# Four projections of an RWKV-7 layer as split fp32r products, with a new front and the residual kept in device memory

## The edit

The tiles k3 to k7, all of r, v2 to v7 and all of wo become split products; k0 to k2 and v0 to v1 stay float32 ("whole tiles") and run first, together. The weights' high parts are made by ScalarE, the low parts by GpSimd (by VectorE for k); the inputs' high parts by ScalarE, the low parts by VectorE (by GpSimd for v). High parts go to `ring_hi`, low parts to `ring_lo`, memory that other stages use later. The first norm no longer scales rows and transposes them again: its row factors are spread by one small matmul a group and multiplied to `x` in the channel layout. `x` is stored to device memory and read back before it is added to; its place serves as scratch in between. The squares for the key norms are taken by ScalarE as each key tile is read, the head sums follow the key projection, and the norm is multiplied in where the unit key is formed, so that the two products a `kt` at the end go.

```diff
+        in_hi = hidsplit[0]
+        in_lo = {"k": hsplit[1], "r": hsplit[1], "v": hsplit[0], "wo": hidsplit[1]}
+FIRST = {"k": 3, "r": 0, "v": 2, "wo": 0}
...
         @block.sync
...
+            eng.wait_ge(sm["tile_read"], TB["xin"] + 10)
+            load(a_x, x[:], sm["x_out"])
+            weights("k", a["rwkv_wk"][0], range(RING + 3), first=RING)
+            eng.wait_ge(sm["x_out"], 16)
+            eng.wait_ge(sm["xm_ready"], KT)
...
-            weights("k", a["rwkv_wk"][0], range(KT), first=RING)
+            weights("k", a["rwkv_wk"][0], range(KT), first=RING + 3)
...
+            load(x[:], a_x, sm["x_in"])
...
         @block.tensor
...
+            pe.wait_ge(sm["row_rstd"], 2)
+            for t, groups in ((TB["rstd"], range(4)), (TB["rstd"] + 1, (4,))):
+                begin(t)
+                for g in groups:
+                    k = P if g < 4 else DEC
+                    o = tset(t) + P * (g % 4)
+                    ins = pe.matmul(ps[:, o:o + k], ssq[0:k, g:g + 1].to_broadcast([k, P]), ident[0:k, 0:k], start=True, stop=True)
+                ins.then_inc(sm["tile_full"], 1)
-            for g in range(5):
-                k = P if g < 4 else DEC
-                pe.wait_ge(sm["rows_scaled"], g + 1)
-                for q in range(2):
-                    transposes(TB["hin"] + 2 * g + q, [xrows[0:k, g, (4 * q + i) * P:(4 * q + i + 1) * P] for i in range(4)])
...
+            PASSES = ((0, 0), (0, 1), (1, 0))
+            def in_parts(name, j, kt):
+                w = WB[name] + j
+                s = tset(WTILE[w])
+                lhs, rhs = (ring_hi[:, w % RING, kt, :], ring_lo[:, w % RING, kt, :]), (in_hi[:, kt, :], in_lo[name][:, kt, :])
+                for n, (u, v) in enumerate(PASSES):
+                    for z in range(2):
+                        ins = pe.matmul(ps[:, s + 512 * z:s + 512 * z + HALF], lhs[u], rhs[v][:, HALF * z:HALF * z + HALF],
+                                        start=kt == 0 and n == 0, stop=kt == KT - 1 and n == len(PASSES) - 1)
+                return ins
+            def split_tiles(name, at, each=None):
+                for j in range(FIRST[name], KT):
+                    w = WB[name] + j
+                    begin(WTILE[w])
+                    if name == "k":
+                        pe.wait_ge(sm["kw_lo"], j - FIRST[name] + 1)
+                    else:
+                        pe.wait_ge(sm["pw_lo"], PW[w] + 1)
+                    for kt in range(KT):
+                        if at is not None and j == FIRST[name]:
+                            pe.wait_ge(sm["in_lo"], at + kt + 1)
+                        ins = in_parts(name, j, kt)
+                    ins.then_inc(sm["tile_full"], 1)
+                    if each:
+                        each(j)
...
-            gemm("k", bufA, None, first=RING)
+            whole_tiles("k", bufA, 0)
+            split_tiles("k", 0)
+            head_sums(TB["kks"], squares)
...
-            gemm("r", bufA, (sm["xm_ready"], 4 * KT))
-            gemm("v", bufB, (sm["xm_ready"], 5 * KT))
-            spread(KT - 2)
+            spread(0)
...
+            split_tiles("r", KT, between)
+            whole_tiles("v", h, 5 * KT)
+            split_tiles("v", 2 * KT)
...
             pe.wait_ge(sm["z_done"], NCH + 1)
-            gemm("wo", yg, None)
+            pe.wait_ge(sm["yg_lo"], KT + 1)
+            split_tiles("wo", None)
...
         @block.scalar
...
-                f(xrows[0:k, g, :], xrows[0:k, g, :], ACT.Copy, scale=ssq[0:k, g:g + 1]).then_inc(sm["rows_scaled"], 1)
+            freed(f(rrow[:, 0:SEQ], bank2(TB["rstd"], SEQ), ACT.Copy))
+            def p_hi(w):
+                act.wait_ge(w_in[w % RING], 16 * (w // RING + 1))
+                if w >= RING:
+                    act.wait_ge(sm["tile_full"], WTILE[w - RING] + 1)
+                f(ring_hi[:, w % RING], ring[:, w % RING], ACT.Copy).then_inc(sm["pw_hi"], 1)
+            def input_high(src, m, kt):
+                act.wait_ge(sm["xm_ready"], m * KT + kt + 1)
+                f(in_hi[:, kt, :], src[:, kt, :], ACT.Copy).then_inc(sm["in_hi"], 1)
...
             for n in range(KT):
+                take(TB["k"] + n)
+                f(two(squares[n]), wide(TB["k"] + n), ACT.Square, scale=pcol("rwkv_k_k", n)).then_inc(sm["prep_sq"], 1)
                 wide_copies(kb[:, n, :], TB["k"] + n)
+                if n == FIRST["k"] - 1:
+                    p_hi(RING)
+                    p_hi(RING + 1)
+                elif n >= FIRST["k"]:
+                    p_hi(n + LOOK)
+            take(TB["kks"])
+            freed(f(two(kn), wide(TB["kks"]), ACT.Sqrt))
+            for kt in range(KT):
+                input_high(bufA, 4, kt)
...
+            act.wait_ge(sm["z_done"], NCH + 1)
+            f(in_hi[:, :, SEQ:T], yg[:, :, SEQ:T], ACT.Copy).then_inc(sm["yg_hi"], 1)
...
         @block.vector
...
+            def normed(kt):
+                seq(v.scalar_tensor_tensor(h[:, kt, :], x[:, kt, :], gain(0, kt), rrow, ALU.mult, ALU.mult))
+                after()
             for kt in range(KT):
+                normed(kt)
+                deltas_x(kt)
+                after()
                 mix(bufA, 2, kt)
+                if kt >= 2:
+                    key_low(kt - 2)
+            key_weight_low(3)
+            key_low(6)
+            mixes(1, range(2))
+            key_low(7)
...
...
-                v.tensor_scalar(kkb[:, kt, :], kb[:, kt, :], pcol("rwkv_k_k", kt), None, ALU.mult).then_inc(sm["prep_s"], 1)
+                v.scalar_tensor_tensor(kkb[:, kt, :], kb[:, kt, :], pcol("rwkv_k_k", kt), rinv[kt], ALU.mult, ALU.mult).then_inc(sm["prep_s"], 1)
...
-                seq(v.tensor_tensor(kkb[:, kt, :], kkb[:, kt, :], rinv[kt], ALU.mult))
-                v.tensor_tensor(ag[:, kt, :], ag[:, kt, :], rinv[kt], ALU.mult).then_inc(sm["unit_done"], 1)
...
+            dve.wait_ge(sm["yg_hi"], KT + 1)
+            v.tensor_tensor(in_lo["wo"][:, :, SEQ:T], yg[:, :, SEQ:T], in_hi[:, :, SEQ:T].bitcast(F32), ALU.subtract).then_inc(sm["yg_lo"], 1)
...
         @block.gpsimd
...
+            def p_lo(w):
+                pool.wait_ge(sm["pw_hi"], PW[w] + KT - FIRST["k"] + 1)
+                p.tensor_tensor(ring_lo[:, w % RING], ring[:, w % RING], ring_hi[:, w % RING].bitcast(F32), ALU.subtract).then_inc(sm["pw_lo"], 1)
```

More of the change, by code:

```diff
@@ L173 @@
 RING = 4
-VTILES = [TB["v"] + j for j in range(3)] + [TB["v3"] + j for j in range(2)] + [TB[f"v{j}"] for j in (5, 6, 7)]
-RTILES = [TB["rlo"] + 3 * j for j in range(KT - 2)] + [TB["r6"] + j for j in range(2)]
-LTILES = [TB["lo2"] + 2 * j for j in range(2)] + [TB["rlo"] + 3 * j + 1 for j in range(KT - 2)]
+VTILES = [TB["v"] + j for j in range(KT)]
+RTILES = [TB[f"q{j}"] for j in range(KT - 2)] + [TB["r6"] + j for j in range(2)]
+LTILES = [TB["lo2"] + 2 * j for j in range(2)] + [TB[f"q{j}"] + 1 for j in range(KT - 2)]
+KKTILES = {0: TB["kk0"], 2: TB["q0"] + 3, 4: TB["q2"] + 3, 6: TB["q4"] + 3}
 WTILE = [VTILES[j] if n == "v" else RTILES[j] if n == "r" else TB[n] + j for n, m in WSEQ for j in range(m)]
+FIRST = {"k": 3, "r": 0, "v": 2, "wo": 0}
+PARTED = [WB[n] + j for n in FIRST for j in range(FIRST[n], KT)]
+PW = {w: i - KT + FIRST["k"] for i, w in enumerate(PARTED)}
 RAW = 2 + SEQ + DB * (2 + DS)
@@ L231, in build @@
         scrap = sb("scrap", [P, 12])
+        x = sb("x", [P, KT, T])
+        ring_hi = rounded("ring_hi", [P, RING, KT, P])
         with nc.sbuf_tensor("arena", [P, A_RING + RING * KT * P], F32) as arena:
             pass
-        hsplit = rounded("hsplit", [P, 2, KT, T])
-        hidsplit = rounded("hidsplit", [P, 2, KT, T])
+        hsplit = [rounded(f"hsplit{u}", [P, KT, T]) for u in range(2)]
+        hidsplit = [rounded(f"hidsplit{u}", [P, KT, T]) for u in range(2)]
         wsplit = rounded("wsplit", [P, 4, 2, KT, P])
+        sb("between", [P, A_RING - A_WSPLIT - 8 * KT * P])
+        ring_lo = rounded("ring_lo", [P, RING, KT, P])
         ring = arena[:, A_RING:A_RING + RING * KT * P].rearrange("p (s k n) -> p s k n", s=RING, n=P)
@@ L298, in build @@
         STATE_BANKS = (1024, 1536, 2560, 3072, 3584)
-        kn = ost[:, 256:256 + T]
-        sel = arena[:, A_H:A_H + 2 * P].rearrange("p (r c) -> p r c", c=P)
-        rinv = [h[:, k + 2, :] if k + 2 < KT else tmp[:, k + 2 - KT, :] for k in range(KT)]
+        kn = x[:, 4, :]
+        sel = x_flat[:, 5 * T:5 * T + 2 * P].rearrange("p (r c) -> p r c", c=P)
+        rinv = [x[:, k % 4, :] for k in range(KT)]
         yg = yb
@@ L604, in head_sums @@
                             ins = pe.matmul(ps[32 * q:32 * q + 32, o:o + HALF], con[:, C_HSUM + 30 - 2 * r:C_HSUM + 62 - 2 * r],
-                                            src[:, 4 * r + q, HALF * z:HALF * z + HALF], start=r == 0, stop=r == 1)
+                                            src[4 * r + q][:, HALF * z:HALF * z + HALF], start=r == 0, stop=r == 1)
                 ins.then_inc(sm["tile_full"], 1)
             def spread(k0):
-                t = TB[f"kk{k0}"]
+                t = KKTILES[k0]
```

(150 more changed lines are left out.)

105 lines of the change are left out of this document (45 added, 60 removed).

## The program it belongs to

```python
h = _rmsnorm(x, p['norm_gain'][i, 0])
xx = xprev - h                                     # token shift
xr, xw, xk, xv, xa, xg = (h + xx * mix[m] for m in range(6))
r = xr @ wr
w_log = -softplus(-(w0 + tanh(xw @ w1) @ w2)) - 0.5
k = xk @ wk
v = xv @ wv
a = sigmoid(a0 + (xa @ a1) @ a2)
g = sigmoid(xg @ g1) @ g2
kk = heads(k * k_k)
kk = kk / maximum(sqrt(sum(kk * kk, axis=-1)), 1e-12)
k = k * (1 + (a - 1) * k_a)
y, s_new = _wkv7_scan(s0, r, decay, k, v, -kk, kk * a)
out = ((groupnorm(y) + bonus) * g) @ wo
x = x + _rmsnorm(out, p['norm_gain'][i, 1])        # then the ConvFFN on _rmsnorm(x)
```

## Baseline

| | |
|---|---|
| time, median of 3 runs | 1866.53 us (1865.02 to 1868.31) |
| the profiled execution's own time | 1869.41 us |
| its span | 1867.6 us |
| PE busy | 1768.5 us (95%) |
| PE weight loads busy | 1599.2 us (86%) |
| VectorE (DVE) busy | 1064.2 us (57%) |
| ScalarE (ACT) busy | 627.5 us (34%) |
| GpSimd (POOL) busy | 572.2 us (31%) |
| chain of waits, by engine | PE 86%, DVE 9%, ACT 2% |
| chain of waits, by line | L930 (split products) 46%, L548 (float32 products) 19%, L713 (recurrence) 13%, L644 4% |

### Its profile

How to read it: one execution, slowest core, us unless ns; L and a number is a source line. 1 busy time by engine, 2 the same in 40 slices (tenths; PEclk the granted TensorE clock), 3 DMA queues, 4 the chain that set the end, 5 groups by cost and what they waited for, 6 DMA issues and landing times.

```text
span 1867.6 us, 43685 instructions
## 1 busy us (share of the span) xinstructions
PE 1768.5 (95%) x18719; PEld 1599.2 (86%) x18719; DVE 1064.2 (57%) x1733; ACT 627.5 (34%) x1075; POOL 572.2 (31%) x527
## 2 busy tenths in 40 slices
PE   6999998999999989999999998999797999999998
PEld 5777778898887769999999996775597999999998
DVE  6248426556555138845637346999417883736625
ACT  2037221222223134534324233102444542423323
POOL 0000000211113034654544444002044554544533
PEclk8999999999998999999999998999898999999999
DMA  6211200000001411233232231213011323223222
GB/s 165 79 35 57 75 1 15 4 15 15 4 15 48 103 58 57 84 97 90 68 92 79 86 88 50 78 42 94 6 54 34 91 78 103 73 87 90 68 74 77
DMA packets 228846, 117.89 MB, mean 63 GB/s; under 512 B 26337, under 2 KB 226489, under 8 KB 228537
## 3 DMA queue, kind: packets, MB, share of 16 engines
q1 hardware_dynamic: 227291, 115.01, 21.8%
q10 hardware_dynamic: 1390, 0.44, 0.1%
HBM read 109.48 MB, written 6.67 MB: 62 GB/s over the span
## 4 chain that ended last, share of the span: by engine, by line
PE 86%; DVE 9%; ACT 2%; issue 1%; DMA 1%; ACTq 1%; SPq 0%; DVEq 0%
PE ps L930 46%; PE ps L548 19%; PE ps L713 13%; PE ps L644 4%; PE ps L1087 2%; DVE arena L1815 1%; DVE x L1620 1%; DVE arena L1817 1%; PE ps L1097 1%; DVE hsplit L1624 1%; DVE tmp L1594 1%; DVE arena L1821 1%; PE ps L559 1%; ACT hsplit L1163 1%; PE ps L689 0%
## 5 line engine op out<-in xcount | busy, mean ns | idle before, releaser
L930 PE MATMUL ps<-hsplit,wsplit 128*128 128x288 f32 x4608 | 626.4, 298 | 30.8 <-DVE hsplit L1624 22.8
L930 PEld LDWEIGHTS ps<-hsplit,wsplit 128*128 128x128 f32 x4608 | 623.7, 191 | 32.5 <-issue 23.3
L2192 POOL TENSOR_TENSOR wsplit<-arena,wsplit 128x1024 fp32r<-128x1024 f32 (+2 forms) x152 | 335.0, 2206 | 351.8 <-ACT wsplit L1380 351.4
L548 PE MATMUL ps<-arena 128*128 128x288 f32 x1344 | 329.8, 407 | 2.3 <-DMA arena<-rwkv_wk 1.6
L548 PEld LDWEIGHTS ps<-arena 128*128 128x128 f32 x1344 | 254.2, 190 | 76.7 <-ACT arena L1211 4.3
L713 PE MATMUL ps<-arena 64*64 64x64 f32 (+2 forms) x7008 | 267.2, 229 | 23.0 <-DVE arena L1815 13.6
L930 PE MATMUL ps<-hidsplit,wsplit 128*128 128x288 f32 x2112 | 284.5, 296 | 1.8 <-DVE hidsplit L2013 1.8
L930 PEld LDWEIGHTS ps<-hidsplit,wsplit 128*128 128x128 f32 x2112 | 282.1, 189 | 2.3 <-DVE hidsplit L2013 2.3
L713 PEld LDWEIGHTS ps<-arena 64*64 64x64 f32 x7008 | 238.7, 137 | 43.3 <-DVE arena L1815 18.8
L1380 ACT ACTIVATE wsplit<-arena 128x1024 fp32r<-128x1024 f32 (+2 forms) x152 | 143.4, 944 | 272.2 <-PE ps L930 250.5
L1998 DVE SCALAR_TENSOR_TENSOR arena<-arena,par 128x512 f32<-128x512 f32 x176 | 151.8, 863 | 18.6 <-ACT arena L1482 6.9
(11 more groups left out here) (234 smaller groups left out, 1695.8 us busy)
## 6 DMA issues: line engine op xcount, KB each, us to landing
arena<-ffn_w_in SPq DMA_DIRECT2D x88, 512.0 KB, 3.9
arena<-ffn_w_out SPq DMA_DIRECT2D x48, 384.0 KB, 3.4
arena<-conv_w_in SPq DMA_DIRECT2D x16, 512.0 KB, 4.0
arena<-rwkv_wk SPq DMA_DIRECT2D x8, 512.0 KB, 7.4
arena<-rwkv_wr SPq DMA_DIRECT2D x8, 512.0 KB, 4.2
arena<-rwkv_wv SPq DMA_DIRECT2D x8, 512.0 KB, 3.9
arena<-rwkv_wo SPq DMA_DIRECT2D x8, 512.0 KB, 5.0
arena<-ffn_w_out SPq DMA_DIRECT2D x16, 256.0 KB, 2.8
```

The costliest lines, as they stand in the source:

```text
L548: ins = pe.matmul(ps[0:m, o:o + HALF], lhs, rhs[:, HALF * z:HALF * z + HALF], start=st, stop=sp)
L930: ins = pe.matmul(ps[:, s + 512 * z:s + 512 * z + HALF], lhs(u, i), rhs[:, v, j, HALF * z:HALF * z + HALF], start=i == 0 and n == 0, stop= ...
L2192: p.tensor_tensor(wsplit[:, at % 4, 1, 0:nf], ring[:, at % 2, 0:nf], wsplit[:, at % 4, 0, 0:nf].bitcast(F32), ALU.subtract)\
```

## On the chip

Change in run time: -1.5%.

| | before | after |
|---|---|---|
| time, median | 1866.3 us (1865.02 to 1868.31) | 1839.63 us (1836.71 to 1840.02) |
| the profiled execution's own time | 1869.41 us | 1839.4 us |
| its span | 1867.6 us | 1837.6 us |
| PE busy | 1768.5 us | 1733.3 us |
| DVE busy | 1064.2 us | 1115.6 us |

The ratio of the times is 0.9852, with a 95% interval of 0.9838 to 0.9866: the kernel is 27 us faster. The time lies 17 us above the forecast, just inside the upper edge of the forecast range.

A forecast was written before the change was run, and what follows sets the result against it. TensorE was taken to set the pace through the four projections. Savings of 16 us (front and keys), 12 (r), 9 (v) and 12 (output projection) made 49, less 1, 2 and 3 left 43: 1823 us, range 1812 to 1840.

The forecast's parts named there:

- Front and keys: Start through key projection: shorter front and cheaper split key tiles save 16 us, 7.5 of it from the cheaper tiles.
- the 1 us of waiting that was set aside: After the key projection: 1 us lost to the wait on the last key square in front of the head sums.
- the prediction let VectorE pace the whole tiles: Three whole key tiles: VectorE sets the pace at 3.4 us for each of 8 rows, ending at about 48 us.
- r, 12 us forecast: Receptance projection: eight split tiles save 1.5 us each, 12 us.
- v, 9 us forecast: Value projection: six split tiles save 1.5 us each, 9 us.
- which have room there: Split projections: the splitting goes to ScalarE, VectorE and GpSimd, claimed to have room for it.
- The output projection, 12 us forecast: Output projection: eight split tiles at 6.3 us instead of 7.8 save 1.5 us each, 12 us.
- The tail in front of it: Before the output projection: splitting the tail of the gated output costs 2 us.
- The rival of the prediction: Receptance and value stretch: saturated ScalarE and VectorE cost TensorE 42 us, time about 1875 us; chance of slower 0.03.
- 3 us were set aside for waits on low parts: Split products: 3 us taken off the saving for TensorE's waits on low parts.

## Review

### Why the prediction was right in direction and 16 us too large

The main cause of the 27 us is the new front (the first norm multiplied in the channel layout, without a second set of transposes) with the split keys: a kernel with these, the key norms and the residual in device memory, but with r, v and the output projection in float32, was 16.8 us faster than before (ratio 0.9910). The split r tiles added about 8.5 us and the split v tiles nothing. The split output projection saved 8.7 us, of which 7.3 went again in front of it. That makes 16.8 + 8.5 + 0 + 8.7 - 7.3 = 26.7 us, where the forecast counted 43.

**Front and keys, 16 us forecast, 16.8 measured: the number right, a part of the mechanism not.** The first key product was put at about 22 us and started at 21.25; the end of the keys was put near 81 us and came at 79.6; the low-rank products started 15.4 us earlier, with the key's head sums (2.1 us) already done and without the 1 us of waiting that was set aside for these. But the prediction let VectorE pace the whole tiles, at 3.4 us a row, to end at about 48 us. VectorE's row took 3.24 us, and yet TensorE set the pace: 5.9 us for its first row at the lower clock, then 2.91 us a row, without a gap, to 47.65 us. That the end fits the forecast is partly luck.

**r, 12 us forecast, 8.5 measured.** With r in float32 behind the same front the stretch took about 74.4 us, split it took 65.9. A wait of 1.4 us for ScalarE ahead of one tile (0.45 us with r in float32), and 8.16 us instead of 6.6 for that tile, at a lower clock for some 3 us, make up most of the difference.

**v, 9 us forecast, 0 measured: here the prediction's step failed.** The step was that the splitting goes to engines "which have room there". Their busy shares over the span did show room; but it isn't free to use on both engines at once. GpSimd took the low parts of the value input (1.9 us each, two of them 0.5 and 3.1 us late for TensorE), and while it ran, VectorE's own 0.75 us products took 1.96 us. VectorE's last sums came late, ScalarE waited 13.4 us for them, and the weight of v4, next in ScalarE's queue, cost TensorE 1.1 us more. After the idle 3.1 us the granted clock fell to the lower of TensorE's two levels, 1.2 of 2.4 GHz (0.50 from 195 to 201 us): a pair of matmuls took 0.48 us instead of 0.265, about 2.6 us for some twelve pairs. When GpSimd wrote zeros instead of subtracting, VectorE's products were back at 0.75 us, v took 54.1 us instead of 62.3, and the kernel was 12.7 us faster than the changed one. Against v in float32, about 62.2 us, that is 8.1 us, so nearly all of the forecast 9 were lost with GpSimd's subtracting. How much of it is VectorE's delay and how much GpSimd's own time is not shown, since a zero fill is also shorter (0.58 us against 1.9).

The Trainium skill, page "SBUF — State Buffer", section "Who interferes with whom", says that a VectorE instruction with two SBUF inputs contends with a GpSimd instruction that reads SBUF, and not with one that only writes it, and it calls the lock on the ports that the two share exclusive. The traces agree on both sides: 1.96 us beside the subtraction, 0.75 beside the zero fill.

It was not one wait but two side by side. With the low parts of the value input moved to VectorE alone v took 59.5 us; with the high parts of the weights of v3 and v4 put ahead in ScalarE's queue alone, 59.8; with both, 56.8 us and a kernel 8 us faster than the changed one (ratio 0.9809 against 0.9852).

**The output projection, 12 us forecast, 8.7 measured.** At the pace of the ConvFFN's split products (152 matmuls in 20 us) eight tiles take 50.5 us; they took 53.7, with a granted clock of 0.90 in the first 20 us, behind an idle wait of 3.9 us. With the low parts of the gated output taken later TensorE waited 1.3 us there and the eight tiles took 51.5 us; with the two edits to v it waited 1.1 and they took 51.4; so most of the difference is the slower clock behind the longer wait.

**The tail in front of it, 2 us forecast, 7.3 measured.** Only the last copy and subtraction were counted. But the first low part already stands in VectorE's queue ahead of the state rows that TensorE needs, which then waits 3.2 us, and the last ones take 2.3 us each beside GpSimd's subtractions for the weights, 0.68 elsewhere. With the projection in float32 again this stretch fell from 366.0 to 358.7 us and the kernel was only 2.6 us slower. How the loss divides between the two is open.

**The rival of the prediction**, TensorE waiting 3 us at each of the 14 split tiles of r and v, did not come: it waited at three of them, 6.2 us in all. But 3 us were set aside for waits on low parts, and in v alone these came to 4.8 us; the slower clock behind a wait was not counted at all.

### What to carry to other kernels

Before side work is given to GpSimd, look at what VectorE does at the same moment: where both read two tensors from SBUF, a VectorE instruction took here as long as GpSimd's beside it (1.9 us beside 1.9), and a busy share no longer shows room. When such work must be near the bottleneck, check the order of each queue too: a long wait of an engine that is off the chain holds whatever stands behind it, and when one wait is taken away, the next may grow. And split an operand at the end of a chain only if what is saved is well above what the split puts in front; here 8.7 us bought 1.4 by the traces, 2.6 by the times.

### What the runs showed of the hardware

- Beside GpSimd's two-input subtraction even a VectorE copy of eight columns took 2.31 us, and 0.16 us where GpSimd rested. Such an instruction counts as busy: VectorE showed 9.97 of 10 us with 7 instructions, and 9.69 with 17 when it wasn't held up.
- What a wait of TensorE costs is not its length alone. Behind the wait of 3.1 us in the split tiles of v the granted clock was 0.50 for 6 us; behind one of 1.4 us in r it was lower for some 3 us; behind two waits of 1.1 us in v, in the kernel with the value input's low parts on VectorE and the two weights ahead in ScalarE's queue, it stayed at 1.00.
